# Latent attention: values as stationary operand, output left transposed, output slots split earlier

## What was changed

The value product swaps its operands: the values (128 x 64 of a head) are the stationary operand and the transposed probabilities stream, so that the output comes out transposed, a head in partitions 0 to 63 and the other in 64 to 127 of a block of 128 tokens. That is the form that the output projection reads, so the "owin" transposes go; ScalarE evicts each block as a high part and VectorE subtracts its low part, once per unit. The division by the row sum can't ride on that eviction any more, so VectorE scales the probabilities (new stage D) before they are transposed. ScalarE takes over two evictions from VectorE: the transposed probabilities and the transposed keys. The latents move to blocks 4 to 7 of the transposed input, which frees blocks 0 to 3 for the outputs. In the plan the output slots are split about a step earlier and in whole slots on ScalarE, two scale-and-shift passes over the residual move into the entry, the exponential is called once ahead of the units, the output projections start at step 10, and the residual and layer norm of token tile 0 are done in pieces during steps 14 and 15.

```diff
@@ -440,29 +442,28 @@
-                        ("uq", (0, 1)), ("rq", (0, 1)), ("qkT", (0, 0)), ("ukv", (0, 1)), ("hi", (6, 0, 1)), ("uq", (1, 0)),
-                        ("lo", (6, 0, 1)), ("qkT", (0, 1)), ("rq", (1, 0)), ("uq", (1, 1)), ("ukv", (1, 0)))
-            before = {1: (("rq", (1, 1)),), 3: (("qkT", (1, 0)),), 4: (("uq", (2, 0)), ("rq", (2, 0))),
-                      5: (("uq", (2, 1)), ("rq", (2, 1))), 6: (("ukv", (2, 0)),), 7: (("qkT", (2, 0)), ("ukv", (2, 1))),
-                      8: (("uq", (3, 0)), ("rq", (3, 0)), ("uq", (3, 1))), 9: (("rq", (3, 1)), ("ukv", (3, 0)), ("ukv", (3, 1))),
-                      12: (("out", (0, 0, 0)),), 13: (("out", (0, 0, 1)),), 14: (("out", (1, 0, 0)),), 15: (("out", (1, 0, 1)),),
-                      16: (("out", (2, 0, 0)),)}
-            behind = {1: (("hi", (7, 0, 1)),), 2: (("hi", (8, 0, 1)),), 3: (("qkT", (1, 1)),), 4: (("hi", (9, 0, 1)),),
-                      5: (("hi", (10, 0, 1)),), 6: (("hi", (11, 0)),), 7: (("qkT", (2, 1)), ("hi", (11, 1))),
-                      8: (("hi", (12, 0)),), 9: (("hi", (12, 1)),), 10: (("owin", (0, 0)), ("hi", (13, 0))),
-                      11: (("owin", (1, 0)), ("hi", (13, 1))), 12: (("hi", (14, 0)),), 13: (("hi", (14, 1)),),
-                      14: (("owin", (0, 1)), ("hi", (15, 0))), 15: (("hi", (15, 1)),), 16: (("out", (2, 0, 1)),)}
-            for n in range(18):
+                        ("uq", (0, 1)), ("exp", 0), ("rq", (0, 1)), ("qkT", (0, 0)), ("scale", (0, 0)), ("ukv", (0, 1)),
+                        ("hi", (6, 0, 1)),
+                        ("uq", (1, 0)), ("lo", (6, 0, 1)), ("qkT", (0, 1)), ("rq", (1, 0)), ("scale", (0, 1)), ("uq", (1, 1)),
+                        ("hi", (7, 0, 1)), ("ukv", (1, 0)))
+            yield from (("S", 0), ("S", 1), ("ukv", (1, 1)), ("qkT", (1, 0)), ("P", 0), ("S", 2), ("P", 1), ("V", 0), ("S", 3),
+                        ("qkT", (1, 1)), ("hi", (8, 0, 1)), ("P", 2), ("V", 1))
+            before = {4: (("uq", (2, 0)),), 5: (("uq", (2, 1)),), 6: (("ukv", (2, 0)),),
+                      7: (("qkT", (2, 0)), ("ukv", (2, 1))), 8: (("uq", (3, 0)), ("uq", (3, 1))),
+                      9: (("ukv", (3, 0)), ("ukv", (3, 1))), 10: (("out", (0, 0, 0)), ("qkT", (3, 1)), ("out", (0, 0, 1))),
+                      11: (("out", (1, 0)),), 12: (("out", (2, 0)),), 13: (("out", (0, 1)),), 14: (("out", (3, 0)),),
+                      15: (("out", (1, 1, 0)),), 16: (("out", (1, 1, 1)), ("out", (2, 1, 0))), 17: (("out", (2, 1, 1)),)}
+            behind = {4: (("hi", (9, 0, 1)),), 5: (("hi", (10, 0, 1)),), 6: (("hi", (11, 0, 1)),), 7: (("qkT", (2, 1)),),
+                      8: (("hi", (12, 0, 1)),), 9: (("hi", (13, 0, 1)),), 10: (("hi", (14, 0, 1)),), 11: (("hi", (15, 0, 1)),),
+                      12: (("hi", (16, 0, 1)),)}
+            for n in range(4, 18):
                 yield from before.get(n, ())
                 for stage, m in attention_step(n, 16):
                     yield stage, m
-                    if (n, stage) == (1, "E"):
-                        yield "ukv", (1, 1)
-                    if n == 9 and stage in ("S", "V"):
-                        yield "qkT", (3, int(stage == "V"))
+                    if (n, stage) == (9, "S"):
+                        yield "qkT", (3, 0)
                 yield from behind.get(n, ())
-            yield from (("out", (3, 0)), ("split", (16, 0, 1)), ("owin", (1, 1)), ("end", 0), ("out", (0, 1)), ("out", (1, 1)),
-                        ("out", (2, 1)), ("next", 0), ("out", (3, 1)))
+            yield from (("next", 0), ("out", (3, 1)))
...
@@ -470,23 +471,21 @@
-            inner = {1: (("rq", (1, 1)),), 11: (("owin", (0, 0)),), 12: (("owin", (1, 0)),), 15: (("owin", (0, 1)),)}
-            outer = {2: (("lo", (7, 0, 1)), ("qkT", (1, 0))), 3: (("qkT", (1, 1)), ("lo", (8, 0, 1))), 4: (("rq", (2, 0)),),
-                     5: (("rq", (2, 1)), ("lo", (9, 0, 1))), 6: (("lo", (10, 0, 1)), ("qkT", (2, 0))),
-                     7: (("qkT", (2, 1)), ("rq", (3, 0))), 8: (("lo", (11, 0)), ("rq", (3, 1)), ("scale", (0, 0))),
-                     9: (("qkT", (3, 1)),), 10: (("lo", (11, 1)),), 11: (("lo", (12, 0)),), 12: (("lo", (12, 1)), ("scale", (0, 1))),
-                     13: (("lo", (13, 0)),), 14: (("lo", (13, 1)), ("scale", (1, 0))), 15: (("lo", (14, 0)), ("scale", (1, 1))),
-                     16: (("lo", (14, 1)), ("lo", (15, 0, 1)))}
-            for n in range(18):
-                if n < 16:
-                    yield "S", n
+            yield from (("S", 0), ("S", 1), ("lo", (7, 0, 1)), ("D", 0), ("D", 1), ("rq", (1, 1)), ("qkT", (1, 0)), ("S", 2),
+                        ("D", 2), ("V", 0), ("S", 3), ("qkT", (1, 1)), ("D", 3), ("scale", (1, 0)), ("V", 1), ("lo", (8, 0, 1)))
+            inner = {4: (("rq", (2, 0)),), 5: (("rq", (2, 1)),), 6: (("lo", (10, 0, 1)),), 8: (("rq", (3, 1)),),
+                     9: (("qkT", (3, 0)),), 10: (("qkT", (3, 1)),), 11: (("lo", (14, 0)),), 12: (("lo", (15, 0)),),
+                     14: (("gate", 0),), 15: (("stat", 0),)}
+            outer = {5: (("lo", (9, 0, 1)),), 6: (("qkT", (2, 0)),), 7: (("qkT", (2, 1)), ("rq", (3, 0)), ("lo", (11, 0))),
+                     8: (("lo", (11, 1)),), 9: (("lo", (12, 0)), ("lo", (12, 1))), 10: (("lo", (13, 0)), ("lo", (13, 1))),
+                     11: (("lo", (14, 1)),), 12: (("lo", (15, 1)),), 13: (("scale", (1, 1)), ("lo", (16, 0))),
+                     14: (("add", 0),), 15: (("stat", 1), ("V", 14), ("norm", 0), ("V", 15), ("lo", (16, 1)))}
+            for n in range(4, 16):
+                yield "S", n
                 yield from inner.get(n, ())
-                if n == 9:
-                    yield "qkT", (3, 0)
-                if 0 < n < 17:
-                    yield "P", n - 1
+                yield "D", n
+                yield "V", n - 2
                 yield from outer.get(n, ())
-            yield from (("split", (16, 0, 1)), ("owin", (1, 1)), ("end", 0))
...
@@ -494,7 +493,16 @@
-        M_KEYS = {0: 3, 2: 4, 4: 7, 6: 8, 8: 11, 10: 15, 14: 16}
+        def mla_block(m):
+
+            g, t, p = mla_unit(m)
+            return 2 * g + p, slice(t * P, (t + 1) * P)
+
+        M_UNITS = {(0, 0): 2, (0, 1): 4, (1, 0): 6, (1, 1): 8, (2, 0): 10, (3, 0): 12, (2, 1): 14, (3, 1): 16}
+
+        M_LATENT = 4
...
@@ -558,7 +566,9 @@
 
         def out_banks(s, t):
 
-            return ([banks[0], banks[5]], [banks[6], banks[7]])[t] if subs[s][0] == "hyb" else Y[t]
+            if subs[s][0] == "ffn":
+                return Y[t]
+            return ([banks[0], banks[5 if subs[s][0] == "hyb" else 1]], [banks[6], banks[7]])[t]
 
...
@@ -1107,35 +1117,34 @@
                             nc.scalar.activation(k_nat[:, t, :, 0:64], kv[:, :, 0:64], ACT.Copy, scale=own)
                             nc.scalar.activation(v_nat[g][:, t, :].rearrange("p (h n) -> p h n", h=4), kv[:, :, 64:128],
                                                  ACT.Copy, scale=own).then_inc(proj_read, 1)
+                        elif stage == "exp":
+                            nc.scalar.activation(early_silu[:, :], neg_half[:, :], ACT.Exp)
+                        elif stage == "qkT":
+                            g, t = m
+                            act.wait_ge(qk4_tr, 2 * g + t + 1)
+                            nc.scalar.activation(mkT[g % 2][:, :, t * P:(t + 1) * P],
+                                                 banks[7][0:96, :].rearrange("p (h n) -> p h n", h=4), ACT.Copy)\
+                                .then_inc(mk_ready, 1)
                         elif stage == "S":
                             b = m % 2
                             act.wait_ge(s_max, A0 + m + 1)
                             if m >= 2:
                                 act.wait_ge(p_tr, A0 + m - 1)
                             if m >= 4:
-                                act.wait_ge(o_att, A0 + m - 3)
+                                act.wait_ge(p_ready, m - 3)
                             for a in range(2):
                                 op = nc.scalar.activation(mP[:, b, a, :], banks[2 + b][:, a * SEQ:(a + 1) * SEQ], ACT.Exp,
                                                           bias=neg_max[:, b, a:a + 1], accum_out=den[:, m % 4, a:a + 1])
                             op.then_inc(s_exp, 1)
+                        elif stage == "P":
+                            act.wait_ge(p_tr, A0 + m + 1)
+                            if m >= 2:
+                                act.wait_ge(pv_done, A0 + m - 1)
+                            nc.scalar.activation(mpT[:, m % 2, :], banks[4][:, :], ACT.Copy).then_inc(pT_ready, 1)
                         elif stage == "V":
-                            g, t, p = mla_unit(m)
+                            k, tok = mla_block(m)
                             act.wait_ge(pv_done, A0 + m + 1)
-                            act.wait_ge(rden_ready, A0 + m + 1)
-                            for a in range(2):
```

(170 more changed lines are left out.)

## The computation

```python
def mla(h, pos, w_down, q_norm, kv_norm, w_uq, w_ukv, w_out):
    cq, ckv, kr = jnp.split(h @ w_down, [C_Q_RANK, C_Q_RANK + C_KV_RANK], axis=-1)
    q = (rms_norm(cq, q_norm) @ w_uq).reshape(bsz, seq, C_HEADS, C_NOPE + C_ROPE)
    kv = (rms_norm(ckv, kv_norm) @ w_ukv).reshape(bsz, seq, C_HEADS, C_NOPE + C_V)
    ...
    s = (q_nope @ k_nope + rope(q_rope) @ rope(kr)) * scale     # per head, 256 x 256
    p = softmax(s)
    o = p @ v
    return o.reshape(bsz, seq, C_HEADS * C_V) @ w_out

def modulated_sublayer(x, mod, g, b, fn, res_w):
    y = fn(x * (1.0 + scale) + shift)
    return layer_norm(DEEPNORM_ALPHA * x + res_w * (1.0 + gate) * y, g, b)
```

## The kernel as it stood

| what | value |
| --- | --- |
| time, median of 3 runs | 1023.66 us (1022.92 to 1024.57) |
| profiled execution: its time, its span | 1023.46 us, 1021.4 us |
| TensorE, VectorE, ScalarE busy over the span | 98%, 79%, 49% |
| score products of unit 2, 4, 10, 15 start at | 752.00, 759.28, 785.65, 803.64 us |
| ScalarE cast of a query piece, of the key/value piece (two) | 0.58 us, 0.48 us each |
| ScalarE high part of a whole slot, VectorE low part | 1.91 us, 2.29 us |

### Profiler output for the unedited kernel

The page is one execution under the profiler, slowest core; times in us unless marked ns, Lnnn a source line. Parts: engine busy times, 40 slices in busy tenths (PEclk is TensorE's granted clock), DMA queues, the critical chain, the costliest instruction groups (busy, mean ns, idle before and its releaser), DMA issues.

```text
span 1021.4 us, 13232 instructions
## 1 busy us (share of the span) xinstructions
PE 998.4 (98%) x5035; PEld 831.7 (81%) x5035; DVE 806.8 (79%) x1203; ACT 502.3 (49%) x756; POOL 51.3 (5%) x101
## 2 busy tenths in 40 slices
PE   7899999999999999999999999999999999999996
PEld 5678888889978778888888888888888888888885
DVE  5889898689889887888779778877888886666455
ACT  3644345376777544343545343443677554443430
POOL 1000000013311000000000000000100000000000
PEclk9999999999999999999999999999999999999998
DMA  9999998558343599979848997973332559757431
GB/s 352 409 353 403 393 377 322 175 186 294 108 144 127 208 380 343 314 285 333 296 144 325 346 325 275 384 254 137 93 99 96 167 191 326 241 197 244 168 124 42
DMA packets 72545, 254.80 MB, mean 249 GB/s; under 512 B 8801, under 2 KB 10337, under 8 KB 72482
## 3 DMA queue, kind: packets, MB, share of 16 engines
q1 hardware_dynamic: 68946, 242.91, 66.0%
q0 software_dynamic: 3104, 10.39, 3.1%
q10 hardware_dynamic: 432, 0.66, 0.2%
HBM read 252.85 MB, written 1.07 MB: 249 GB/s over the span
## 4 chain that ended last, share of the span: by engine, by line
PE 88%; DVE 4%; DMA 4%; ACT 3%; issue 1%; DVEq 0%; SPq 0%; ACTq 0%
PE bank L1922 27%; PE bank L1926 26%; PE bank L1925 26%; DMA w_raw<-in_w_dram 2%; PE bank L2368 2%; DMA arena<-in_ada_w_dram 1%; PE bank L2044 1%; PE bank L2067 1%; PE bank L2034 1%; PE bank L2055 1%; PE bank L2155 1%; PE bank L2185 0%; ACT arena L930 0%; PE bank L1895 0%; PE bank L2329 0%
## 5 line engine op out<-in xcount | busy, mean ns | idle before, releaser
L1244 DVE TENSOR_TENSOR w_lo<-w_raw,w_hi 128x2048 fp32r<-128x2048 f32 (+3 forms) x162 | 344.9, 2148 | 23.2 <-ACT w_hi L896 23.1
L1922 PE MATMUL bank<-w_hi,hT_hi 128*128 128x512 f32 (+3 forms) x832 | 329.8, 396 | 2.6 <-DVE hT_lo L1298 1.1
L1926 PE MATMUL bank<-w_lo,hT_hi 128*128 128x512 f32 (+3 forms) x832 | 319.3, 384 | 0.0
L1925 PE MATMUL bank<-w_hi,hT_lo 128*128 128x512 f32 (+3 forms) x832 | 318.7, 383 | 0.0
L896 ACT ACTIVATE w_hi<-w_raw 128x2048 fp32r<-128x2048 f32 (+3 forms) x152 | 281.2, 1852 | 32.6 <-DMA w_raw<-in_w_dram 22.3
L1922 PEld LDWEIGHTS bank<-w_hi,hT_hi 128*128 128x128 f32 x832 | 156.4, 188 | 33.3 <-DVE hT_lo L1298 3.6
L1926 PEld LDWEIGHTS bank<-w_lo,hT_hi 128*128 128x128 f32 x832 | 156.3, 188 | 31.0
L1925 PEld LDWEIGHTS bank<-w_hi,hT_lo 128*128 128x128 f32 x832 | 156.8, 188 | 26.9
L1018 ACT ACTIVATE arena<-bank 128x256 f32<-128x256 f32 x88 | 33.6, 382 | 279.0 <-PE bank L1926 278.9
L1263 DVE SCALAR_TENSOR_TENSOR arena<-arena,c_row 128x1024 f32<-128x1024 f32 x131 | 155.8, 1218 | 8.0 <-ACT c_row L971 7.6
L1922 PE MATMUL bank<-w_hi,fT_hi 128*128 128x512 f32 x352 | 138.1, 392 | 1.9 <-DVE fT_lo L1802 1.9
(11 more groups left out here) (251 smaller groups left out, 944.6 us busy)
## 6 DMA issues: line engine op xcount, KB each, us to landing
w_raw<-in_w_dram SPq DMA_DIRECT2D x306, 512.0 KB, 5.8
arena<-in_ada_w_dram SPq DMA_DIRECT2D x132, 512.0 KB, 7.5
m_o<-in_ada_w_dram SPq DMA_DIRECT2D x10, 512.0 KB, 7.0
gate_row<-gate_scratch POOLq DMA_DIRECT2D x6, 512.0 KB, 5.0
arena<-in_ln_g_dram POOLq DMA_DIRECT2D x6, 512.0 KB, 4.8
arena<-in_ln_b_dram POOLq DMA_DIRECT2D x6, 512.0 KB, 6.0
w_raw<-in_w_dram SPq DMA_DIRECT2D x8, 256.0 KB, 2.8
w_raw<-in_w_dram SPq DMA_DIRECT2D x8, 192.0 KB, 2.8
```

Of the source, the lines that this page charges most:

```text
L1244: op = nc.vector.tensor_tensor(w_lo[:, j0 % RING, c], raw_of(j0)[:, c], w_hi[:, j0 % RING, c].bitcast(F32), ALU.subtract)
L1922: mm = nc.tensor.matmul(dst, a_hi, b_hi, start=start, stop=False)
L1925: nc.tensor.matmul(dst, a_lo, b_hi, start=False, stop=False)
L1926: return nc.tensor.matmul(dst, a_hi, b_lo, start=False, stop=stop)
```

## On the chip

Run time went up by 0.63%.

| what | before | changed |
| --- | --- | --- |
| time, median | 1023.35 us (4 runs) | 1029.76 us (4 runs, 1028.70 to 1030.39) |
| ratio to the kernel before | | 1.0063 (95% interval 1.0051 to 1.0075) |
| profiled execution: its time, its span | 1023.46 us, 1021.4 us | 1028.7 us, 1026.6 us |
| TensorE, VectorE, ScalarE busy over the span | 98%, 79%, 49% | 97%, 78%, 49% |

The kernel became 0.63% slower. The 5.2 us between the two profiled spans were lost in the attention stage: from the first score products to the first transposes of token tile 1 for the next sublayer, 747.92 to 831.15 us had become 747.85 to 836.18 us.

What follows compares the result with a forecast made beforehand. TensorE was taken as the bound in attention units 4 to 15, at full clock. From 1023.7 us, 1.8 for transposes and 1.2 for waits came off and 1.8 was added: 1022.5 us, range 1016.5 to 1027.

Steps and rivals of the forecast that it cites:

- The value product: In attention units 4 to 15, forecast not to get cheaper: 0.84 us today, with eight records of 128 columns instead of 64.
- the charge of 1.8 us for the longer path over ScalarE and VectorE: VectorE waits in order for the exponential before normalising: 1.8 us added, most of the delay slipping into later units.
- 29 us on ScalarE for units 4 to 9: ScalarE's summed work in units 4 to 9 with added evictions, casts and weight splits: some 29 us, against 26.4 us.
- A slower end: Rival: the longer chain from maximum to eviction stalls TensorE 0.5 us in every unit, giving about 1027 us.
- The output transposes: Sixteen transposes leave TensorE's path, at 0.44 us per four, saving 1.8 us.
- The 1.2 us for waits: Saving from the stall before the second half of the output transposes, and perhaps a smaller gap around the last key transposes.
- The subtraction of 0.69 us in the chain: Low-part subtraction before the second half of the output transposes, where the chain leaves TensorE; its stall was to go.
- its way to a faster end: Rival: the two value halves run side by side, 16 times 0.42 us come off, and the time is near 1016 us.
- The hybrid layer's products: Similar products into half the output partitions, taking 1.04 us, their plain sum; read as no overlap of two halves.

## Afterwards

### Why the prediction was wrong

The prediction was 1022.5 us, faster, with a range of 1016.5 to 1027 us; the changed kernel took 1029.76 us.

**Main cause: the output projections were put where they read outputs that aren't ready, and the wait also took TensorE's clock down.** Step n of the plan has the scores of unit n, the transposes of unit n - 1 and the values of unit n - 2, with a projection ahead of them. The new plan starts the output projections at step 10, and in steps 12, 14 and 16 it asks for the unit whose value product was issued just before. The output of that unit is evicted by ScalarE behind two exponentials and an eviction of later units, and its low part is made by VectorE behind a division: TensorE waited 1.95 us at step 12 while its projection stood ready but for that. Then the clock was granted at 0.69 over five microseconds. With only the projections of steps 12 and 13 exchanged, wait and fall went and the kernel took 1025.81 us. So 3.6 of the 6.4 us were this one place (4.0 by the times alone), and the two traces differ by 3.6 us in steps 12 and 13 and by almost nothing elsewhere. With the wait filled by useless transposes it took 1027.69 us and the clock stayed up: of the 3.46 us from unit 11 to unit 12, 2.01 are the wait and 1.45 the half clock.

**The step that failed** is the charge of 1.8 us for the longer path over ScalarE and VectorE, with the reason that the delay would slip into later units, "which have output products to fill with". These products are consumers of the units themselves. I had summed the engines' work by step (29 us on ScalarE for units 4 to 9, which had taken 26.4 us; it was busy 25.3 of the 30.5 us that they took now) and not followed, for each filler, which semaphore it waits for and where its producer stands in the order of the other two engines. The diff held it: slot 2 needs units 0 to 9, and in step 11 VectorE makes the low part of unit 9 after the division of unit 11. In place of the 1.8 us came some 6.9 us more of waits and 1.6 us of half clock. This counts, in the traces of both kernels, what each piece of TensorE's work took from its start to the start of the next beyond the least that such a piece takes: 9.9 us of waits in the stage, 4.9 of them in front of the projections of steps 12, 14 and 16, against 3.0 us before.

**A slower end was named, but its mechanism is the small part.** The prediction's way to it was the longer chain of a unit (maximum, exponential, division, transpose, eviction), 0.5 us in every unit, to about 1027 us. Such waits are there, but early: 0.39 and 0.69 us in steps 4 and 5. Without the division at all the kernel took 1028.37 us; its trace is 1.1 us shorter from unit 0 to unit 7, and the gaps of steps 12 and 14 were still 1.81 and 1.79 us. Taking work from ScalarE didn't help either: with the eviction of the probabilities put back on VectorE the kernel took 1030.64 us. That edit loads VectorE in turn, so it doesn't clear ScalarE alone.

**The output transposes** were priced about rightly at 1.8 us for sixteen (1.5 us from start to start). The 1.2 us for waits were not there to be had. The subtraction of 0.69 us in the chain had left TensorE idle for only 0.1 us, since the value product of unit 15 ran beside most of it. Of the 1.1 us in all gaps before, 0.97 us lay at the last key transposes, and 0.98 us lie there now. And in the last steps there is too little independent work to cover the new waits: half a projection moved ahead of step 14 cut its gap from 1.86 to 0.28 us, but raised that of step 16 from 0.71 to 2.30 us, at 1025.76 us.

**The value product** did get cheaper, against the prediction: 0.59 instead of 0.84 us. But the first product behind takes 0.43 instead of 0.28 us, so a unit gains 0.10 us and the sixteen, by this estimate, 1.6 us, not the 16 times 0.42 us that the prediction gave for two halves side by side, its way to a faster end. Two things changed at once, and no run separates them: the stationary operand has 64 columns instead of 128, and the two halves write different output partitions in turn. That the halves overlap in part is argued from an estimate: four records of 256 columns of the score products take 0.86 us, so eight of 128 columns, one after another, should take about as long, and they took 0.59 us. The Trainium skill, TensorEngine Tiling (Array Packing), section Tiling Modes, says that tiles of 64 columns run in parallel and that a change of the tiling mode drains the engine; the trace fits both, with 0.25 us gained and 0.15 us given back per unit. The split rests on modelled ends of the products; only the 0.10 us is firm. The hybrid layer's products, from which I had read that halves don't overlap, mostly stay in one half for two products running, so they didn't show it.

**What stays open.** The exchange leaves 2.9 us over the kernel before. The waits before steps 14 and 16 (1.86 and 0.71 us) are there, some executions with a fall of the clock behind the first, and those of steps 4 and 5 (0.39 and 0.69 us). With a copy of ScalarE moved behind the key and value casts the wait of the key transposes shrank, worth 0.5 us from unit 9 to unit 10. These were not taken apart further, and no run moves the residual passes alone. Counted from start to start, 6.9 us more of waits and 1.6 us of clock, less 3.4 us, give the 5.1 us by which the stage grew in the trace; the 3.4 us are about what the sixteen transposes (1.5 to 1.8 us) and the value products (1.6 us) should save. Counted by the idle times that show, 5.8 us more, the sum would miss over 1 us, because short waits show less than they cost: from unit 4 to unit 5 it took 3.84 instead of 3.26 us, with only 0.39 us shown as idle.

### What to carry to other kernels

A filler is only a filler if its own inputs are old: before a product is moved ahead to cover a wait, follow each of its semaphores to the producer's place in that engine's order, and let it be at least one full step behind. Where work is evicted in order behind the next unit's chain, its consumer belongs a step later: here exchanging two independent projections gave back 3.6 us, twice what leaving out the sixteen transposes had saved. A wait of some 2 us on TensorE is to be priced with the clock that may fall behind it: here 2.01 us of wait came with 1.45 us of half clock.

### What the runs showed of the hardware

A gap of TensorE of some 2 us can be followed by half clock: behind 1.95 us the clock was at 0.69 over 800 to 805 us, behind 2.30 us at 0.89 over 815 to 830 us. With the 1.95 us filled by transposes it stayed at 1.00. A gap of 1.86 us before step 14 was followed by a fall in three profiled executions (with the gap of step 12 filled, 0.66 over 810 to 815 us; with the copy moved, 0.83 over 805 to 815 us; with the eviction on VectorE, 0.76 over 815 to 820 us) and by none in two (the changed kernel, and the exchange alone). Where the rest was alike, the fall cost 1.5 to 1.6 us: 8.28 and 8.36 us from unit 13 to unit 14, instead of 6.76 and 6.78 us.

That splits a kernel's times: with the exchange alone five of ten executions lay at 1024.79 to 1025.24 us and five at 1026.39 to 1026.90 us. The mean granted clock, which is known for each, was 0.998 in all of the first five and 0.996 or 0.997 in all of the others. The two groups lie 1.5 us apart, which is the price of one fall. Only one execution of each kernel has a trace, so where the clock fell in the others is not shown.

Value products with 64 stationary columns, into alternating halves of the output partitions: eight records of 128 streamed columns took 0.59 us, where eight of 64 columns with 128 stationary columns had taken 0.84 us. An overlap of the two halves would explain it, but no run shows it apart from the narrower operand.
